# A hybrid decoder layer on eight cores: the tap loads and the bonus' head sums change places

## The edit

The head sums and bonus products leave `elem`; groups 0 to 3 are done behind the scores of chunk 0, groups 4 to 7 behind those of chunk 1. So `rkb` gets eight buffers in place of two, and its wait for the sum two groups back is gone. In passes 1 to 3 the first three tap loads are issued in the recurrence behind the transposes of chunk 7, in pass 0 behind the sample states and ahead of two weight loads and the history loads. `KC` is 8.

```diff
--- before.py
+++ after.py
@@ -278,7 +278,7 @@
     E = [x.rearrange("p (c q) -> p c q", c=8) for x in several(118028, 2, 8 * 65, F32)]
     Es = [x.rearrange("p (c q) -> p c q", c=16) for x in several(122188, 2, 16 * 5, F32)]
     Kx, Rx = several(122828, 2, 576, BF16), several(125132, 2, 576, BF16)
-    sqb, rkb = several(127436, 2, 576, BF16), several(129740, 2, 576, BF16)
+    sqb, rkb = several(127436, 2, 576, BF16), several(129740, KC, 576, BF16)
     la1, lmix = several(117760, 2, 577, F32), several(122376, 2, 576, F32)
 
 
@@ -491,9 +491,10 @@
 
         def headsum(p, kc, what, src, ready, free):
             q.wait_ge(*on(ready, p, kc))
+            src = src if len(src) == KC else src * 4
             for si, (c0, c1) in enumerate(segs(p)):
                 b = bank(ALL, (what, p, kc, si), (free, p, kc, si))
-                P.matmul(psb[b][:, 0:c1 - c0], lhsT=bones, rhs=src[kc % 2][:, c0:c1], start=True, stop=True).then_inc(*done("pe." + what, p, kc, si))
+                P.matmul(psb[b][:, 0:c1 - c0], lhsT=bones, rhs=src[kc][:, c0:c1], start=True, stop=True).then_inc(*done("pe." + what, p, kc, si))
 
         def elem(p):
             for kp_ in range(3):
@@ -505,9 +506,6 @@
                 if kc + 1 < KC:
                     proj(p, kc + 1, 1)
                     proj(p, kc + 1, 2)
-                if kc > 0:
-                    headsum(p, kc - 1, "rk", rkb, "dve.el:rkb", "dve.bon")
-            headsum(p, KC - 1, "rk", rkb, "dve.el:rkb", "dve.bon")
 
         def scores(p, ci):
             q.wait_ge(*on("pool.R", p, KC - 1))
@@ -642,6 +640,9 @@
                     state_y(p, ci)
                 elif step == "D":
                     dense(p, units[ci])
+                if step == "S" and ci < 2:
+                    for kc in range(ci * 4, ci * 4 + 4):
+                        headsum(p, kc, "rk", rkb, "dve.el:rkb", "dve.bon")
             if p == LASTP:
                 q.wait_ge(*on("pool.H", p, 7))
                 for g in range(2):
@@ -1316,14 +1317,9 @@
                 V.tensor_tensor(out=QR[:, kc, 0:8, 0:64], in0=c64(kn[s][:, 0:512]), in1=E[s][:, :, 0:64], op=ALU.mult).then_inc(*done("dve.el:Q", p, kc))
                 if p == 0:
                     V.tensor_tensor(out=s4(QR[:, kc, 8, 0:64]), in0=s4(kn[s][:, 512:576]), in1=Es[s][:, :, 0:4], op=ALU.mult).then_inc(*done("dve.el:Q", p, kc))
-                if kc >= 2:
-                    q.wait_ge(*on("pe.rk", p, kc - 2, last))
                 q.wait_ge(*on("dve.mix", "proj", p, i0 + 1, s, last))
-                V.scalar_tensor_tensor(out=rkb[s][:, 0:n], in0=Rx[s][:, 0:n], scalar=pc("r_k", kc), in1=kp[s][:, 0:n], op0=ALU.mult, op1=ALU.mult).then_inc(*done("dve.el:rkb", p, kc))
-                if kc > 0:
-                    bonus(p, kc - 1)
+                V.scalar_tensor_tensor(out=rkb[kc][:, 0:n], in0=Rx[s][:, 0:n], scalar=pc("r_k", kc), in1=kp[s][:, 0:n], op0=ALU.mult, op1=ALU.mult).then_inc(*done("dve.el:rkb", p, kc))
             btilde(p, KC - 1)
-            bonus(p, KC - 1)
 
         def scores(p, ci):
             mk, ml = (cs("s_kq"), cs("s_sl")) if ci == 8 else (cs("m_kq"), cs("m_sl"))
@@ -1368,6 +1364,9 @@
                     state(p, ci)
                 elif step == "E":
                     gated(p, units[ci])
+                if step == "S" and ci < 2:
+                    for kc in range(ci * 4, ci * 4 + 4):
+                        bonus(p, kc)
 
         def samples():
             Kh, Bh = [h8(t) for t in tok[0][0:2]]
@@ -1630,6 +1629,10 @@
                 if step == "D":
                     for stage, i in behind.get(ci, ()):
                         load(stage, p, i)
+                if step == "T" and ci == 7 and p > 0:
+                    q.wait_ge(*on("pe.tok", "KB", p, 7))
+                    for kc in range(3):
+                        taps(p, kc)
                 if step == "S":
                     q.wait_ge(*on("dve.sc", "B1", p, ci))
                     G.tensor_tensor(out=zof(ci, 0), in0=NM[ci % 4][:, :, 0:64], in1=bc_mid(eqm, 8), op=ALU.add).then_inc(*done("pool.Z0", p, ci))
@@ -1680,15 +1683,14 @@
             wkv(p)
             if p == 0:
                 samples()
+                q.wait_ge(*on("pe.sS", KC - 1, 1))
+                for kc in range(3):
+                    taps(p, kc)
                 load("ro", p, 1)
             load("gatea", p, 0)
             if p == 0:
-                q.wait_ge(*on("pe.sS", KC - 1, 1))
                 for s in range(4):
                     G.dma_start(out=hist[s][0:120, :], in_=sconv[4 * s:4 * s + 4, :, :].rearrange("s r d -> (s r) d")).then_inc(*done(f"dma.hist{s}", s, by=16))
-            q.wait_ge(*on("pe.tok", "KB", p, 7))
-            for kc in range(3):
-                taps(p, kc)
             for kc in range(KC):
                 q.wait_ge(*on("act.y", p, 7))
                 if p == 0:
```

## The computation

```python
c = lax.conv_general_dilated(ext, conv_w[:, None, :], ...) + conv_b          # width 31, depthwise
...
y, s_new = _wkv_scan(r, decay, k, v, kk, a, wkv)                             # token by token
...
y_n = y_n.reshape(B, T, D_R) * lnx_g + lnx_b
bonus = (jnp.sum(r * k * r_k, axis=-1, keepdims=True) * v).reshape(B, T, D_R)
o_b = ((y_n + bonus) * g) @ w_rwkv_out
```

## Baseline

| | |
|---|---|
| time, median of 3 runs | 2260.15 us (2258.76 to 2345.45) |
| the profiled execution's own time | 2263.22 us |
| its span, slowest core (core 4) | 2262.2 us (cores 2224.9 to 2262.2) |
| PE (TensorE matmul) busy | 1729.9 us, 76% |
| DVE (VectorE) busy | 991.7 us, 44% |
| ACT (ScalarE) busy | 1010.5 us, 45% |
| POOL (GpSimd) busy | 487.1 us, 22% |
| chain that ended last | PE 56%, DVE 13%, ACT 12%, issue 11%, DMA 6% |

### One profiled run, no edit

The page is one execution under the profiler, slowest core; times in us unless marked ns, Lnnn a source line. Parts: engine busy times, 40 slices in busy tenths (PEclk is TensorE's granted clock), DMA queues, the critical chain, the costliest instruction groups (busy, mean ns, idle before and its releaser), DMA issues.

```text
span 2262.2 us, 54232 instructions; the slowest of 8 cores (2224.9 to 2262.2 us)
## 1 busy us (share of the span) xinstructions
PE 1729.9 (76%) x21400; PEld 927.0 (41%) x21400; DVE 991.7 (44%) x1485; ACT 1010.5 (45%) x2134; POOL 487.1 (22%) x579
## 2 busy tenths in 40 slices
PE   2857775587899667768799767868799767749698
PEld 1336642343443245533344345523344345524343
DVE  2685424234422854334432854334432854315331
ACT  3856523343425734443435744443434745425331
POOL 1441141014000521123110521123110521111300
PEclk9879887699899978989899878989799979979899
DMA  5440268367684423367696423266696333265685
GB/s 115 72 70 4 41 128 172 68 163 138 134 148 115 76 41 59 56 117 139 133 176 145 76 51 59 54 119 132 133 176 140 63 58 59 40 128 120 126 143 118
DMA packets 89702, 232.04 MB, mean 103 GB/s; under 512 B 40112, under 2 KB 54448, under 8 KB 74063
## 3 DMA queue, kind: packets, MB, share of 16 engines
q0 software_dynamic: 33840, 171.39, 43.7%
q1 hardware_dynamic: 55615, 57.18, 8.7%
HBM read 375.26 MB, written 15.27 MB: 173 GB/s over the span
## 4 chain that ended last, share of the span: by engine, by line
PE 56%; DVE 13%; ACT 12%; issue 11%; DMA 6%; POOL 1%; SPq 1%; DVEq 0%; ACTq 0%; POOLq 0%
PE psall L472 18%; PE psall L835 11%; PE psall L859 10%; PE psall L551 2%; PE psall L793 2%; PE psall L571 2%; PE psall L522 2%; DMA wball<-w_wide 2%; PE psall L818 1%; DVE SH L1507 1%; DMA xu<-x_p 1%; DMA SH<-SH 1%; ACT SH L903 1%; PE psall L535 1%; DVE SH L1312 1%
## 5 line engine op out<-in xcount | busy, mean ns | idle before, releaser
L472 PE MATMUL psall<-hT,wball 128*128 128x512 bf16 (+2 forms) x2320 | 487.1, 366 | 11.7 <-ACT SH L969 6.0
L472 PEld LDWEIGHTS psall<-hT,wball 128*128 128x128 bf16 x2320 | 203.0, 103 | 252.8 <-issue 73.5
L835 PE MATMUL psall<-SH 128*128 128x512 bf16 (+1 forms) x1280 | 239.9, 350 | 5.4 <-ACT SH L1189 5.4
L859 PE MATMUL psall<-SH 128*128 128x512 bf16 (+1 forms) x1088 | 237.5, 379 | 0.0
L1351 DVE TENSOR_TENSOR SH<-psall,SH 128x512 bf16<-128x512 f32 x161 | 106.8, 688 | 221.0 <-ACT SH L986 201.6
L835 PEld LDWEIGHTS psall<-SH 128*128 128x128 bf16 x1280 | 109.8, 100 | 131.0 <-issue 17.7
L859 PEld LDWEIGHTS psall<-SH 128*128 128x128 bf16 (+1 forms) x1088 | 106.0, 99 | 130.1 <-issue 5.9
L793 PE MATMUL psall<-SH 128*64 128x512 bf16 x1024 | 127.5, 405 | 36.4 <-DMA SH<-xu 21.7
L1515 DVE TENSOR_TENSOR SH<-psall,SH 128x512 bf16<-128x512 f32 (+1 forms) x160 | 91.8, 595 | 132.4 <-ACT SH L1202 132.4
L1202 ACT ACTIVATE SH<-psall 128x512 f32<-128x512 f32 (+1 forms) x160 | 80.1, 521 | 141.3 <-PE psall L835 139.3
L989 ACT CAST SH<-psall 128x512 bf16<-128x512 f32 x161 | 95.6, 601 | 69.4 <-PE psall L551 69.4
(11 more groups left out here) (220 smaller groups left out, 3127.5 us busy)
## 6 DMA issues: line engine op xcount, KB each, us to landing
SH<-w_wide POOLq DMA_DIRECT2D x64, 1024.0 KB, 10.2
wball<-w_wide POOLq DMA_DIRECT2D x56, 1024.0 KB, 9.4
wball<-w_narrow POOLq DMA_DIRECT2D x52, 512.0 KB, 10.5
SH<-taps POOLq DMA_DIRECT2D x32, 512.0 KB, 7.7
xu<-x_p SPq DMA_DIRECT2D x24, 512.0 KB, 7.5
SH<-xu SPq DMA_DIRECT2D x64, 135.5 KB, 6.7
gain<-gains SPq DMA_DIRECT2D x16, 512.0 KB, 6.4
y_p<-SH SPq DMA_DIRECT2D x16, 512.0 KB, 2.7
```

The costliest lines, as they stand in the source:

```text
L472: m = P.matmul(psb[bs[si]][:, 0:c1 - c0], lhsT=w[:, k, oc * 128:(oc + 1) * 128], rhs=rhs[:, k, c0:c1], start=(k == 0), stop=(k == nk - 1))
L835: m = P.matmul(psb[k][:, 0:c1 - c0], lhsT=w[:, kc, oc * 128:(oc + 1) * 128], rhs=h2T[:, kc, c0:c1], start=(kc == 0), stop=(kc == KC - 1))
L859: m = P.matmul(psb[ks[b]][0:r, :], lhsT=aT[:, fg * 8 + f, b * 128:b * 128 + r], rhs=w[:, f, :], start=(fg == 0 and f == 0), stop=(fg == 3 ...
```

## Timing with the edit

New time over old: 0.9889, so faster.

The changed kernel took 2231.34 us (median of four runs, 2227.68 to 2370.0) against 2259.45 us for the kernel before. The ratio, which rests on undisturbed runs alone, is 0.9889 with a 95% interval of 0.9858 to 0.992: 1.1% faster, 25 us by the ratio (18 to 32).

What follows compares the result with a forecast made beforehand. The prediction took VectorE to set the pace in the elementwise stage and the convolution to wait for its tap loads. From 2260 us it took 17 (elementwise) and 23 (taps), added 10 (recurrence): 2230 us, range 2210 to 2252.

Steps and rivals of the forecast that it cites:

- the three tap loads: Between recurrence and convolution: issued about ten microseconds earlier, they save 9 us in each of two passes, 5 in the third: 23.
- The step that failed: Elementwise stage: bonus product out of the loop ahead of the scan saves 4.2 us a pass, 17 us in all.
- The price in the recurrence: First two chunks of the recurrence: the moved sums and products cost 2.5 us a pass, 10 us in all.
- The rival that was named: Moved products delay the recurrence's first chunks, convolution waits for its input: 44 us lost against 17 gained, 2287 us; no separate chance.

## Review

### Why the time came out as forecast, and the forecast's sum did not

The kernel became 25 us faster (18 to 32) where 30 were forecast, so the time is right. But one term of the sum, 17 us for the elementwise stage, was wrong by its whole size, and the other terms, off the other way, made up for about half of it. So the total came near the forecast partly by luck.

**The main cause: the three tap loads.** GpSimd issued them only when the recurrence was over, and the convolution's first product waited for them, 7.37 us in one pass of the slowest core and up to 10.93 on another. The three issues also stood ahead of the copies that feed the group norm, whose first product came 1.6 us sooner behind the recurrence in pass 1 and 1.2 us in pass 2. Issued behind chunk 7's transposes, some 22 us ahead of the convolution, they are waited for nowhere. With this part alone the kernel took 0.9907 of the time before (0.9879 to 0.9935), and the stretch from the recurrence to the convolution went from 192.7 to 164.0 us over the four passes; in the changed kernel it is 165.1. The forecast had 9 us in each of two passes and 5 in the third; the changed kernel shows 9.2, 9.3 and 6.5, and 2.6 in the first pass, for which nothing was counted. This step held.

**The step that failed: "taking the product out of the loop shortens seven of the eight groups by about 0.60 us each".** It read the scan's start 0.60 us behind the product as time that the product cost. The elementwise stage did not move: 263.2 us before, 263.5 after, and 263.0 with the products alone moved, a kernel that took 1.0025 of the time before (0.9999 to 1.0051). VectorE's scan and GpSimd's multiplication by `wa`, which runs beside it in the same group, exclude each other. GpSimd's starts first in these groups, and the scan ends 1.08 us behind it whatever stands ahead: with the product there the scan shows 1.51 us, without it 2.11. The product had filled time in which the scan could not run. Cutting the multiplication to 16 columns showed it: the scan fell to 1.2 us, and only then did the product cost its 0.58 us a group, 12.3 us over the stage (253.1 with it, 240.8 without). It stands ahead of six of a pass's eight scans, not of seven as the forecast counted. What the forecast missed stood in the trace before: the scan shows 1.51 us in the loop, but 1.22 in the first group of the pass, which has no GpSimd multiplication beside it. The second group even shows the change in advance: it has the multiplication but as yet no product ahead of its scan, and there the scan takes 2.11 us (kernel before, pass 2):

```profile
1241.93 1.22 DVE L1301 TENSOR_TENSOR_SCAN SH<-cstb_sb,SH 128x512 f32<-128x512 bf16 x1
...
1250.47 1.47 POOL L1612 TENSOR_TENSOR SH<-SH 128x512 f32<-128x512 f32 x1 [1.96 <-DVE SH L1316]
1250.91 2.11 DVE L1301 TENSOR_TENSOR_SCAN SH<-cstb_sb,SH 128x512 f32<-128x512 bf16 x1
```

The Trainium skill, page "SBUF — State Buffer", section "Who interferes with whom", says that a VectorE instruction with two inputs in SBUF contends with a GpSimd instruction that reads SBUF, that one with at most one such input (outside the two-port modes) does not, and that the one that comes second is blocked rather than slowed. The trace agrees: the scan reads two tensors in SBUF, and 1.08 us of the 1.21 that it takes alone lie behind GpSimd's end, so it is held up rather than slowed; the product reads one from PSUM and one from SBUF and ran its usual 0.68 us from 1259.76 us on while GpSimd worked until 1260.79. Which of the two comes second cannot be told from the recorded starts (see the last section).

**The price in the recurrence was over-sized.** 2.5 us a pass were forecast, 10 in all; the recurrence went from 580.9 to 585.1 us in the changed kernel, 582.0 with the products alone moved. Passes 1 and 2 lost 1.2 and 0.8 us: VectorE had a gap of 4.55 us behind the first scores, and chunk 1's scores came no later than before (in pass 1, 10.7 us behind chunk 0's on the mean of the cores, where it had been 11.2). Pass 0 lost 5.4 us, and 4.0 with the products alone moved: it has two segments, so each four groups are eight products, which take 3.00 us, and the inverse's product behind them waits 1.42 us for its bank (changed kernel, pass 0):

```profile
159.59 3.00 DVE L1278 TENSOR_TENSOR SH<-psall,SH 128x512 bf16<-128x512 f32 x8
...
162.53 1.06 PE L569 MATMUL psall<-SH 64*64 64x128 bf16 x16 [1.42 <-DVE SH L1278]
```

That wait is part of the loss; the rest was not traced. The stretch behind pass 0's recurrence was 2.6 us shorter, but that is no return of the loss: it was 2.2 us shorter with the tap loads alone moved, where pass 0's recurrence lost 0.4 us. Pass 3's recurrence was 3.2 us shorter, and 2.5 with the products alone moved; why was not tried.

**A term that the forecast lacked: the convolution gives 3 us back.** It takes 194.3 us in place of 191.1, and 195.4 with the tap loads alone moved, so these are the reason. The tap loads now go out next to two weight loads and to the copies of the convolution's input, and one such copy in pass 1 takes 31.35 us to land. The longest takes 25.8 to 34.0 us, by core, and 30.7 to 34.3 with the tap loads alone moved, where it took 14.0 to 21.4 before. How the loads hold the copy up was not traced. The convolution's third group of products waits 3.49 us for it. The chain of waits, then the timeline of the changed kernel:

```profile
944.14 31.35 DMA SH<-xu
975.49 0.24 issue
975.73 6.41 PE psall L794 x32
```

```profile
938.89 1.63 POOL L1665 DMA_DIRECT2D SH<-taps  x3 [3.17 <-PE psall L533]
940.50 1.07 POOL L1581 DMA_DIRECT2D wball<-w_wide  x2
...
975.73 4.87 PE L794 MATMUL psall<-SH 128*64 128x512 bf16 x21 [3.49 <-DMA SH<-xu]
```

Pass 3 gains less because the copies are issued only after the final state's store and two gain loads, at 1962 us, behind the recurrence. The convolution there already waited 21.9 us for them on core 0 and still waits 14.34; from their first issue to its start it is 9.9 us, where it was 16.9 with the tap loads issued 6 us ahead of them:

```profile
1962.33 6.66 SPq L1823 DMA_DIRECT2D SH<-xu  x8
1972.22 4.05 PE L794 MATMUL psall<-SH 128*64 128x512 bf16 x18 [14.34 <-DMA SH<-xu]
```

**The rival that was named did not come.** The products did not delay the recurrence by 11 us a pass, and the convolution's wait for its input took back 3 us, not all.

In sum, in mean spans over the cores: 27.6 us gained ahead of the convolution, 3.2 given back in it, 4.2 paid in the recurrence, nothing from the elementwise stage, and 1.4 less in what remains: 21.6 us, from 2238.5 to 2216.9.

### What to carry to other kernels

An instruction that stands right ahead of the critical one costs its length only if the next could have run in its place; compare the same instruction in a group without the neighbour engine's work, and in one that already lacks what the change takes out, and see whether its end, and not its start, keeps a fixed distance from something else. Of two changes made together the stage times of each alone tell which one pays: here the tap loads alone had the whole gain, and a load moved forward must be followed to what else goes through the DMA engines in that time.

### What the runs showed of the hardware

VectorE's scan over two tensors in SBUF (512 columns) took 1.21 to 1.23 us beside a GpSimd multiplication cut to 16 columns, and 1.51 or 2.11 us beside one of 1.47 us, ending 1.08 us behind it. The profile counts the time held up as busy time of the engine that waits: VectorE's rose from 991.7 to 1004.6 us at the same 1485 instructions.

Either of the two can be the one that waits, and the recorded starts do not tell which. In the second group of pass 0 (576 columns, kernel before) GpSimd's start stands about 0.5 us ahead of the scan's on every core. Yet on cores 0 and 3 the scan took 2.36 us and GpSimd's multiplication 1.65, and on the other six the scan took 1.35 and the multiplication 2.85 (core 0, then core 1):

```profile
83.54 1.65 POOL L1612 TENSOR_TENSOR SH<-SH 128x576 f32<-128x576 f32 x1 [2.35 <-DVE SH L1318]
84.05 2.36 DVE L1301 TENSOR_TENSOR_SCAN SH<-cstb_sb,SH 128x576 f32<-128x576 bf16 x1
...
84.02 2.85 POOL L1612 TENSOR_TENSOR SH<-SH 128x576 f32<-128x576 f32 x1 [2.35 <-DVE SH L1318]
84.53 1.35 DVE L1301 TENSOR_TENSOR_SCAN SH<-cstb_sb,SH 128x576 f32<-128x576 bf16 x1
```
